# Decoder block on eight cores: stores issued by another engine, layer norm in three steps, output weights of the convolution held on chip

### What is the reference?

```python
# per sequence: h = [16 meta tokens; x] is 2064 x 1024, all weights given
u = rms_norm(h, pre_mix_g)
p = u @ w_in                                   # 1024 -> 7168: a, gate, q, k, v, two branch gates
g_conv, g_attn = split(sigmoid(p[..., o4:] + gate_b))
y = depthwise_conv(a * sigmoid(gate), dw_w) + dw_b        # causal, width 31
y_conv = silu(layer_norm(y, ln_g, ln_b)) @ w_conv_out
# attention, 16 heads of 64, queries in blocks of 128, mask s < t:
z = q @ k.T / 8;  r = reversed cumsum of softplus(z)
y_attn = (exp(z - r) @ v) @ w_attn_out
h = h + rms_norm((g_conv * y_conv + g_attn * y_attn) @ w_o, post_mix_g)
u = rms_norm(h, pre_ffn_g)
h = h + rms_norm((silu(u @ Wa) * (u @ Wb)) @ w_ffn_out, post_ffn_g)   # d_ff = 2816
```

### What does the change do?

- YS, GS, LO and the stores of the attention output (YO, before part of YV) are issued by ScalarE, which also writes the tiles they store, and are held back in a list `stores` that is emptied after the next Z, or when a buffer is needed. TS is issued by SyncE.
- Layer norm: LD of a group, which needs GpSimd's root, stands one block later than the group's `ls`, just ahead of the next `ls`; `lb` comes one block, and the silus (LS) two blocks after `ls`. Three yg buffers, two dg buffers, statistics in two sets of columns.
- w_conv_out is loaded once into wco (16 KB per partition); there is one ycs in place of two, and four gcL in place of three. A gate load waits for the store of four products before, and is issued behind the product after that one. The script has 24 GAP elements of cost 1.0 in place of 2.
- The 24 casts of w_o and w_ffn_in stand at units 18, 22, ... 110, before at units 16 to 39.

```diff
@@ ln_script
-    s = [("GL", 0), ("GL", 1), ("LL", 0), ("LL", 1)] + gate()
-    for G in range(NG + 1):
-        if G < NG:
-            s += gate() + [("LC", G), ("LQ", G)]
-        if G:
-            s += [("LS", G - 1, c) for c in range(4)]
-        s += gate() if len(gates) > 1 and G < NG else []
-        if G:
-            s += [("LS", G - 1, c) for c in range(4, 8)]
-            if G + 1 < NG:
-                s.append(("LL", G + 1))
-        if G < NG:
-            s += pieces_of(("ls", G)) + gate() + pieces_of(("lb", G))
-            if gates and len(gates) > 3 * (NG - 1 - G):
-                s += gate()
+    s = [("GL", 0), ("GL", 1), ("LL", 0), ("LL", 1), ("LL", 2)] + gate() + gate()
+    for b in range(NG + 2):
+        n = max(0, len(gates) - 3 * max(0, NG + 1 - b))
+        if 2 <= b:
+            s += [("LS", b - 2, c) for c in range(4)]
+        if b < NG:
+            s += [("LC", b), ("LQ", b)]
+        s += gate() if gates else []
+        if 2 <= b:
+            s += [("LS", b - 2, c) for c in range(4, 8)]
+            if b + 1 < NG:
+                s.append(("LL", b + 1))
+        if b < NG:
+            s += pieces_of(("ls", b))
+        for _ in range(min(len(gates), 2 + (n > 2))):
+            s += gate()
+        if 1 <= b <= NG:
+            s += pieces_of(("lb", b - 1))
+        s += [] if gates else [("GAP",)]
@@ co_script
-    s = [("CL", 0), ("CL", 1)] + [("RL", n) for n in range(3)] + [("GAP",), ("GAP",)]
+    s = [("CL", 0)] + [("RL", n) for n in range(4)] + [("GAP",)] * 6
     for g in range(4):
         for f in range(KC):
             s += pieces_of(("co", g, f))
-        if g + 2 < 4:
-            s.append(("CL", g + 2))
+        if g < 3:
+            s += [("CL", g + 1)] + [("GAP",)] * 6
@@ make_plan, flush6 and flush5
+        waiting = [x[0] for x in stores]
+        if waiting.count("GS") > 1 or (job[0] == "cv" and "YS" in waiting):
+            plan.extend(stores)
+            stores.clear()
         plan.append(("E6", job))
         if job[0] == "cv":
-            plan.append(("YS", job))
+            stores.append(("YS", job))
         elif job[0] == "gt":
-            plan.append(("GS", job))
+            stores.append(("GS", job))
...
         if job[0] == "ls":
             plan.append(("LP", job[1]))
-            plan.append(("LD", job[1]))
         if job[0] == "co":
             plan.append(("TS", job))
-            if 8 * job[1] + job[2] + 3 < 32:
-                plan.append(("RL", 8 * job[1] + job[2] + 3))
+            n = 8 * job[1] + job[2]
+            if 1 <= n <= 28:
+                plan.append(("RL", n + 3))
+
+    def flush_stores():
+        plan.extend(stores)
+        stores.clear()
@@ make_plan, emit and the loop over the units
+                if job[0] == "ls" and job[1]:
+                    plan.append(("LD", job[1] - 1))
+                if job == ("lb", NG - 1):
+                    plan.append(("LD", NG - 1))
...
         if el[0] == "LS" and el[2] == KC - 1:
-            plan.append(("LO", el[1]))
+            stores.append(("LO", el[1]))
...
             plan.append(("Z", u, c))
+            flush_stores()
             for _ in range(n6):
                 flush6()
             while yv:
-                plan.append(("YV", yv.pop(0)))
+                k = yv.pop(0)
+                plan.append(("YV", k))
+                stores.append(("YO", k))
...
-    CASTS.setdefault(16 + _k, []).append(_k)
+    CASTS.setdefault(18 + 4 * _k, []).append(_k)
@@ gpsimd; YS, GS, LO and YO stand in the scalar block and TS in the sync block, with the waits that they had
                 elif kind == "RL":
                     n = it[1]
                     g, f = n // 8, n % 8
-                    if n >= 3:
-                        e.wait_ge(f5_mm, mm_n[("co", (n - 3) // 8, (n - 3) % 8)])
-                    e.dma_start(out=ring[n % 3][:], in_=wslab(w_conv_out[:, 128 * f:128 * f + 128])).then_inc(ld_rg[n % 3], 16)
-                    if n >= 3:
-                        e.wait_ge(st_t1[n % 3], 16 * (n // 3))
-                    e.dma_start(out=gcL[n % 3][:], in_=gt_d[g, :, f, :]).then_inc(ld_rg[n % 3], 16)
+                    if n >= 4:
+                        e.wait_ge(st_t1[n % 4], 16 * (n // 4))
+                    e.dma_start(out=gcL[n % 4][:], in_=gt_d[g, :, f, :]).then_inc(ld_rg[n % 4], 16)
@@ tensor
-                            n = 8 * g + f
-                            if piece == 0:
-                                e.wait_ge(ld_rg[n % 3], 32 * (n // 3 + 1))
-                                if f == 0:
-                                    e.wait_ge(ld_ycs[g % 2], 16 * (g // 2 + 1))
-                            w, ws, src, us = ring[n % 3], slice(0, 128), ycs[g % 2], slice(0, 512)
+                            if piece == 0 and f == 0:
+                                e.wait_ge(ld_wco, 32)
+                                e.wait_ge(ld_ycs, 16 * (g + 1))
+                            w, ws, src, us = wco, slice(128 * f, 128 * f + 128), ycs, slice(0, 512)
```

More of the change, by code:

```diff
@@ L161, in make_plan @@
     plan = []
-    pend6, pend5 = [], []
+    pend6, pend5, stores = [], [], []
     def flush6():
         job = pend6.pop(0)
+        waiting = [x[0] for x in stores]
+        if waiting.count("GS") > 1 or (job[0] == "cv" and "YS" in waiting):
+            plan.extend(stores)
+            stores.clear()
         plan.append(("E6", job))
         if job[0] == "cv":
-            plan.append(("YS", job))
+            stores.append(("YS", job))
         elif job[0] == "gt":
-            plan.append(("GS", job))
+            stores.append(("GS", job))
         elif job[0] == "pv" and job[2] == 4 and 0 < job[1] + 1 < NP:
@@ L198, in emit @@
                 flush5()
+            flush_stores()
+        if el[0] == "XS":
+            flush_stores()
         if el[0] == "P" and el[2] == 0:
@@ L344, in make_plan @@
         flush6()
-    plan += [("YV", k) for k in yv]
+    for k in yv:
+        plan += [("YV", k), ("YO", k)]
+    flush_stores()
     u = NU - 1
@@ L487, in build_program @@
     gaw = [sb("gaw%d" % i, [128, KC, 128], BF16, RG + 28672 + 2048 * i) for i in range(2)]
[L488 to L495, removed]
+    yg = [sb("yg%d" % i, [128, KC, 128], F32, RG + 4096 * i) for i in range(3)]
+    lnb = [sb("lnb%d" % i, [128, KC, 128], BF16, RG + 12288 + 2048 * i) for i in range(2)]
+    dg = [sb("dg%d" % i, [128, 256], F32, RG + 16384 + 1024 * i) for i in range(2)]
+    yst = [sb("yst%d" % i, [128, KC, 128], BF16, RG + 24576 + 2048 * i) for i in range(2)]
+    wco = sb("wco", [128, KC, D], BF16, RG)
+    ycs = sb("ycs", [128, KC, 512], BF16, RG + 16384)
+    gcL = [sb("gcL%d" % i, [128, 512], F32, RG + 24576 + 2048 * i) for i in range(4)]
     wat = sb("wat", [128, KC, D], BF16, QP)
@@ L573, in build_program @@
         cast_f = sem("cast_f")
-        ld_yg = [sem("ld_yg%d" % i) for i in range(2)]
+        ld_yg = [sem("ld_yg%d" % i) for i in range(3)]
         ln_cp = sem("ln_cp")
@@ L581, in build_program @@
         st_ycs = [sem("st_ycs%d" % i) for i in range(2)]
-        ld_ycs = [sem("ld_ycs%d" % i) for i in range(2)]
-        ld_rg = [sem("ld_rg%d" % i) for i in range(3)]
-        st_t1 = [sem("st_t1_%d" % i) for i in range(3)]
+        ld_ycs = sem("ld_ycs")
+        ld_wco = sem("ld_wco")
+        ld_rg = [sem("ld_rg%d" % i) for i in range(4)]
+        st_t1 = [sem("st_t1_%d" % i) for i in range(4)]
         ld_wat = sem("ld_wat")
@@ L752, in _ @@
                         e.wait_ge(st_sg[1], 16 * sg_stores[1])
-                        for r in range(3):
-                            e.wait_ge(st_t1[r], 16 * (11, 11, 10)[r])
+                        for r in range(4):
+                            e.wait_ge(st_t1[r], 16 * 8)
                         e.wait_ge(st_ya[0], 16 * 30)
@@ L762, in _ @@
                     mix_load(8 * it[1] + it[2] + 4)
+                elif it[0] == "TS":
+                    _, g, f = it[1]
+                    f4 = f % 4
+                    e.wait_ge(ev5, ev_n[it[1]])
+                    e.dma_start(out=t1_d[g, :, f, :], in_=gcL[f4][:]).then_inc(st_t1[f4], 16)
                 elif it[0] == "YV" and it[1] == NU // 2 - 2:
@@ L874, in _ @@
                     e.dma_start(out=wsl3[b][:, :, 128:256], in_=wslab(w_in[:, D + c * 128:D + (c + 1) * 128])).then_inc(ld_w3[b], 16)
[L875 to L881, removed]
                 elif kind == "GL":
@@ L894, in _ @@
                         e.wait_ge(st_y, 32 * 16)
-                    if G >= 2:
-                        e.wait_ge(silu_done, 8 * (G - 1))
+                    if G >= 3:
+                        e.wait_ge(silu_done, 8 * (G - 2))
                     src = y_d[:, 128 * G:128 * G + 128].rearrange("(c p) n -> p c n", p=128)
[L898 to L903, removed]
+                    e.dma_start(out=yg[G % 3][:], in_=src).then_inc(ld_yg[G % 3], 16)
                 elif kind == "CL":
@@ L909, in _ @@
                             e.wait_ge(st_sg[i], 16 * sg_stores[i])
```

(56 more changed lines are left out.)

15 lines of the change are left out of this document (5 added, 10 removed).

### Where does the old version spend its time?

One profiled execution on the slowest core, in us unless ns is written; L12 is line 12 of the kernel. 1 busy time (PEld: TensorE's weight loads), 2 busy tenths in 40 slices (PEclk: granted clock), 3 DMA queues, 4 the chain that ended last, 5 costly groups with the idle time before them and its releaser, 6 DMA issues.

```text
span 2234.8 us, 29473 instructions; the slowest of 8 cores (2169.9 to 2234.8 us)
## 1 busy us (share of the span) xinstructions
PE 1576.4 (71%) x10472; PEld 718.1 (32%) x10472; DVE 1254.4 (56%) x961; ACT 798.4 (36%) x1169; POOL 357.4 (16%) x579
## 2 busy tenths in 40 slices
PE   3664875887879665656655535455579898999998
PEld 2331342343433322232232211112234343444443
DVE  2895895889988755766655644345262223232212
ACT  4642332443434357666776621011022212122111
POOL 3202112111010112112221132230011101010000
PEclk9787997999999877877877667677789999999999
DMA  5569999966674865566544499998878725234230
GB/s 141 104 96 118 112 165 146 148 102 108 107 119 79 113 121 123 105 117 121 110 98 108 111 179 159 190 150 175 250 229 225 204 95 189 92 137 171 90 133 38
DMA packets 488990, 300.49 MB, mean 134 GB/s; under 512 B 418816, under 2 KB 447616, under 8 KB 480656
## 3 DMA queue, kind: packets, MB, share of 16 engines
q1 hardware_dynamic: 349312, 191.10, 38.8%
q0 software_dynamic: 139536, 107.50, 28.2%
HBM read 213.08 MB, written 63.96 MB: 124 GB/s over the span
## 4 chain that ended last, share of the span: by engine, by line
PE 42%; DMA 20%; issue 12%; ACT 10%; DVE 9%; POOL 3%; SPq 3%; ACTq 0%; DVEq 0%; POOLq 0%
PE pp L1399 9%; DMA t_d<-gcL 7%; PE pp L1462 7%; PE pp L1445 6%; PE pp L1449 6%; DVE om L1116 4%; DMA aT<-aw 4%; PE pp L1350 3%; DMA h<-x 2%; SPq L746 2%; ACT L1045 2%; PE pp L1421 2%; DVE aw L1125 2%; PE pp L1287 2%; PE pp L1307 2%
## 5 line engine op out<-in xcount | busy, mean ns | idle before, releaser
L1116 DVE TENSOR_TENSOR_SCAN om<-om,ones 128x144 f32<-128x144 f32 (+15 forms) x256 | 616.9, 2444 | 42.6 <-ACT om L974 42.5
L974 ACT ACTIVATE om<-pp 128x832 f32<-128x832 f32 (+12 forms) x352 | 295.1, 840 | 728.2 <-PE pp L1287 451.6
L1125 DVE TENSOR_TENSOR aw<-om 128x144 bf16<-128x144 f32 (+15 forms) x256 | 321.2, 1296 | 23.9 <-DMA aT<-aw 23.6
L1445 PE MATMUL pp<-u2T,wsl 128*128 128x512 bf16 x704 | 177.5, 398 | 36.8 <-DVE hT L1236 31.6
L1236 DVE TENSOR_TENSOR hT<-pp,sl 128x512 bf16<-128x512 f32 x88 | 60.2, 690 | 239.2 <-PE pp L1449 217.1
L1399 PE MATMUL pp<-uT,gaw 128*128 128x512 bf16 x512 | 158.3, 460 | 50.4 <-ACT sgl L1008 18.9
L1399 PE MATMUL pp<-uT,wsl 128*128 128x512 bf16 (+1 forms) x640 | 141.3, 362 | 63.7 <-DVE ubf L1156 28.0
L1399 PE MATMUL pp<-ycs,ring 128*128 128x512 bf16 x256 | 92.6, 517 | 126.6 <-DMA gcL<-gt_d 119.3
L1399 PE MATMUL pp<-uT,wq 128*128 128x512 bf16 (+1 forms) x576 | 148.9, 403 | 46.4 <-ACT sgl L1008 14.3
L1449 PE MATMUL pp<-u2T,wsl 128*128 128x512 bf16 x704 | 168.4, 382 | 0.0
L1462 PE MATMUL pp<-wfo,hT 128*128 128x512 bf16 x704 | 152.6, 379 | 4.2 <-DVE hT L1236 4.2
(11 more groups left out here) (107 smaller groups left out, 1801.0 us busy)
## 6 DMA issues: line engine op xcount, KB each, us to landing
wsl<-wffin_bf SPq DMA_DIRECT2D x44, 1024.0 KB, 5.4
gt_d<-sgl POOLq DMA_DIRECT2D x64, 256.0 KB, 2.9
wsl<-wo_bf SPq DMA_DIRECT2D x16, 1024.0 KB, 6.6
wffin_bf<-w_ffn_in POOLq DMA_DIRECT2D x22, 512.0 KB, 14.2
xt<-x SPq DMA_DIRECT2D x16, 512.0 KB, 6.8
y_d<-ys POOLq DMA_DIRECT2D x32, 256.0 KB, 4.1
yg<-y_d POOLq DMA_DIRECT2D x16, 512.0 KB, 4.6
ring<-w_conv_out POOLq DMA_DIRECT2D x32, 256.0 KB, 7.1
```

The source lines that it names most:

```text
L974: e.activation(out=om[s][:, :, b + off:b + off + w], in_=ppv(n % 2)[:, :, 0:w], func=AF.Sigmoid, scale=-0.125).then_inc(om_done, 1)
L1116: e.tensor_tensor_scan(out=keys, data0=keys, data1=ones1[:, 0:1].to_broadcast([128, n]), initial=1.0, op0=ALU.mult, op1=ALU.mult).then_inc ...
L1125: e.tensor_tensor(out=aw[u % 3][:, h, b:E], in0=om[u % 3][:, h, b + 1:E + 1], in1=om[u % 3][:, h, b:E], op=ALU.subtract).then_inc(mu_done, 1)
L1445: ins = e.matmul(bank(2 * fi)[:, :], wsl5[b][:, kc, fi * 128:(fi + 1) * 128], u2T[g % 2][:, kc, :], start=kc == 0, stop=kc == KC - 1)
```

### How fast was the old version?

| | |
|---|---|
| time, median of three (lowest to highest) | 2224.13 us (2219.87 to 2224.26) |
| profiled execution: its own time; span of its slowest core | 2236.81 us; 2234.8 us |
| spans of the eight cores in it | 2169.9 to 2234.8 us |
| mean granted TensorE clock | 0.852 to 0.861 |
| busy: TensorE, VectorE, ScalarE, GpSimd | 71%, 56%, 36%, 16% |
| convolution output stage (first gcL load to last store issued) | 1296.8 to 1521.5 us |
| layer-norm and gates stage (first yg load issued to last ycs_d store landed) | 779.0 to 1293.9 us |

### What was predicted before the run?

Prediction: no engine limit; waits on stores and gate loads bound the output stage, GpSimd's blocked queue and late root the layer norm. 85 + 45 + 10 = 140 us, from 2224 to 2084 us, range 2015 to 2160 us.

### Did it help?

The kernel now needs 3.2% less time.

The kernel after takes 2148.87 us (median; 2138.89 to 2156.81), the kernel before 2222.0 us in the same comparison: the ratio is 0.9676, with a 95% interval of 0.9626 to 0.9727, so about 72 us less. The prediction was 2084 us; the direction was right, the time lies inside the stated range (2015 to 2160 us), and the gain is about half of what was forecast. The profiled execution of the kernel after has spans from 2097.8 to 2155.3 us on its cores and a mean granted TensorE clock of 0.860 to 0.876.

A forecast was written before the change was run, and what follows sets the result against it.

The forecast's parts named there:

- the distance of a block: Layer-norm stage: root used one block later, expected with the moved stores to save 45 us, half of TensorE's wait.
- The output stage: Convolution output stage: TensorE's 119.3 us wait for gate loads goes nearly whole, some idle time returning; counted 85 us.
- a chain from store to gate load: Convolution output stage: GpSimd waits 132.0 us for gcL stores before gate loads, TensorE then 119.3 us for those loads.
- an ordinary wait: Convolution output stage: some freed idle time returns once VectorE and TensorE set the pace; allowed for in the 85 us.
- The layer norm: Layer-norm stage: late root costs VectorE 124.6 us and TensorE 93.8 us; half of TensorE's wait counted, 45 us.
- GpSimd's blockade: Layer-norm stage: GpSimd waits 221.5 us before gate stores ScalarE has not written, delaying the root; the change removes it.
- The casts: Spreading the casts relieves the DMA engines early and loads them later, where weight reloads are gone: 10 us.
- The tail: The part after about 1550 us, claimed to stay as it is.
- The way to the other side: Stores on ScalarE and SyncE delay every attention unit by tenths of a microsecond: 2240 us; chance of slower 0.05.

The follow-up runs named there:

- the output part alone: Kernel before plus weights in wco, one ycs, four gcL, t1 stores issued by SyncE, 24 GAP elements: 2157.94 us, ratio 0.9694.

### Why was the prediction right in direction and twice too large?

**What set the measured time.** The kernel became 72 us faster because of the convolution output stage, and no more than that because in the new layer-norm order the silus stand directly behind the spread that they need, and ahead of the copies that the next sums need. With the output part alone in the kernel before it took 2157.94 us (ratio 0.9694, 68 us less); the whole change gave 72 us. All the rest, the moved stores, the layer norm's distance and the spread casts, nets to 4 us, which is within the intervals, because the order inside the layer-norm block takes back about as much as they bring: with one gate product and the two copies put ahead of the silus the kernel took 2098.98 us (ratio 0.9418), and with the old layer-norm order 2090 and 2094 us. The predicted 2084 us are within 10 us of that last kernel, but that is chance: it lacks the distance of a block on which the prediction counted.

**The output stage, predicted at 85 us: its wait was the right one, the size too large.** The prediction said that a chain from store to gate load sets the pace, and that weights on chip, a fourth buffer and an older store would free it. TensorE's 119.3 us for those loads became none on the slowest core, and VectorE waits 12.9 us once. The part alone measured 68 us: 34 in its own stage, 23 in the convolution's and 12 in the layer norm's. In the whole change the stage went from 219 to 187 us in the median of the cores with two attention units more in it; those two are what the convolution's stage lost, 20 us of VectorE's work there and 25 us more in the output stage. The added GAP elements moved them, and how much of the 68 us that dealing brings by itself was not measured. Some of the idle time came back as an ordinary wait, as the prediction said: TensorE waits 39.5 us for VectorE to finish the product before, 7.3 us in the kernel before. What was missed is the wait for ycs, the layer norm's output: with one buffer the load of 1 MB can start only when the last product of the group is done. TensorE waits for the three later loads 27 us on one core and 52 us on the slowest. With these loads left out the kernel took 2135.07 us, 13 to 19 us less than the kernel after. The prediction left this wait out of its sum, though the change's diff shows ycs going from two buffers to one. That 68 and 19 come near 85 proves nothing: the kernel without the loads also moves 3 MB less.

**The layer norm, predicted at 45 us: this step failed.** The prediction said that moving the stores takes away GpSimd's blockade, and the distance of a block the rest. The waits it named did go: in the kernel after, VectorE's wait for the root, 138 us over the stage before, is no longer among the long ones. The stage became only 15 us shorter (528 to 513), and with the output part alone it was already at 516 us, so the layer norm's own changes are worth some 3 us there. VectorE waits as long as before, only for other things. Its three longest waits add up to 193 us in the stage before (138.3 for the root, 35.8 for the sums, 18.6 for the attention's sigmoids) and to 186 us after (77.4 for sigmoids, 68.7 for the spread's product, 40.0 for the sums). Two things were not seen.

First, the blockade was not in the stores alone. With only the stores moved, the kernel took 2220.46 us (ratio 0.9943, some 13 us less than before), and VectorE still waited 121.3 us for the root, because the load of the next yg stood ahead of it in the same queue and waited up to 41.4 us for silus. With the stores moved and three yg buffers in the old order that load waits 24.4 us in all and VectorE 52.0 us for the root, and the stage is 459 us long. The store waits of 221.5 us in the profile before were the wait that came first in the queue; the next was hidden behind it. That the third buffer is what freed the queue is read from these two traces, which differ in the output part, the casts and the second dg buffer as well; it was not run by itself. In the kernel after, the third buffer is used up by the distance: the load again needs the silus just issued and waits 319.9 us in all, and only because the root is needed a block later does nobody wait for it.

Second, the sum took "a block later" as more distance everywhere. It is more between the sums and the spread, but less between the spread and the silus. Before, a gate product and both copies stood between them; after, nothing of the layer norm or of the gates stands between them on ScalarE, while VectorE still has the normalization of 2.4 us to do and sometimes a scan before it, and the copies for the next group's sums stand behind four silus. ScalarE waited 31.8 us for the normalization, changed its function table 104 times in the stage (1283 ns each; 100 times in the kernel before, 90 times with the old order and all else as after), and waited 45.5 us for gate stores, and TensorE waited 43.8 us for the copies. Put ahead of the silus, one gate and the copies gave the stage 47 us back (466 us), with the three steps and the buffers kept. ScalarE's wait for the normalization fell to 2.9 us, TensorE's for the copies to 5.7, and VectorE's three waits to 139 us (73.7 for sigmoids, 37.8 for the spread, 27.6 for the sums). So what came back lies in the waits for the spread and the sums; the wait for sigmoids stayed, and its cause is open. How much of the 47 us is the silus' place and how much the copies' was not separated.

The Trainium skill (ScalarE: Activation LUTs, "What ACT_TABLE_LOAD costs") gives about 1283 ns for a table load, and with a drain about 2.66 us for each switch. The load agrees with the trace to the nanosecond. The drain is not to be seen where ScalarE had work ready, so here a change of table costs 1.28 us: the load at 936.84 us starts 0.02 us after the silu before it ends, and the sigmoid starts at 938.13 us, as the load ends.

**The casts, predicted at 10 us: right within what could be measured.** With the casts put back, the convolution's stage is 527 us in place of 503, the layer norm's 505 in place of 513, and the whole ratio 0.9744 in place of 0.9676, some 15 us; that it eases the early part and loads the later one is as the prediction had it. It is more than it would have been without the moved stores: with the stores alone moved, the convolution's stage grew from 534 to 553 us. The trace of that run shows GpSimd no longer held up by stores there (139.1 us for ys and 279.6 us for yas before, none after), the casts on w_ffn_in taking 31.0 us to land in the median where they took 14.2 us, and TensorE waiting 57.5 us for transposes in place of 41.5 us. With the casts put back in the kernel after they take 41.2 us, with the casts spread 13.9 us. That casts issued without the stores between them crowd one another is the likely cause; no run changes it alone. Stores and casts together are worth 8 us there: 503 us, against 511 with the output part alone.

**The tail, predicted as unchanged: right.** What follows the output stage takes 702 us before and 703 us after.

**The way to the other side.** The prediction feared that stores on ScalarE would delay every unit. The stores themselves cost little (0.33 us of ScalarE's queue each for a gate, 0.54 us of GpSimd's before). With the stores alone moved the kernel did not become slower; its convolution's stage did, by 19 us, but with the casts spread as well that is gone. The Trainium skill (Trainium Kernel Development and Optimization, "Key Constraints") says that the DMAs issued from several engines run on the same 16 DMA engines, and that issuing from several at once only saves the sequencer's issue time. The 13 us of that run don't test this, as a queue that was freed of waiting and one that was freed of issuing look the same in its time.

**The sum.** 140 us were added up from 85 us for the gate loads' wait, 45 us for the root's and 10 us for the casts. The two waits are real in the profile before, but nothing was set against them for the waits that the change adds: the reload of ycs, and the silus right behind their spread and ahead of the copies. The first measured 13 to 19 us; the order of silus and copies in the block measured 50 to 57 us.

### What carries over to other kernels?

When a step is moved a block later, measure both of its distances, to its producer and to its consumer: an engine that walks one common list waits at the consumer just as well, and what stands behind it in the list is late too, here the copies for the next sums. When the head of an in-order queue is freed, look for the next wait in the same queue before counting the gain; here stores and a buffer load stood one behind the other, and taking away the first alone brought 13 us. And when a buffer is given up for another (ycs for wco), the wait for its reload belongs into the sum: 13 to 19 us here.

### What was not expected of the hardware?

- Over a third of ScalarE's busy time in the layer-norm stage is table loads: 104 loads of 1283 ns, 133 us of 362 us, since silus and sigmoids alternate with the units. The old order with the units dealt as after needs 90, the kernel before 100.
- Transposing DMAs on SyncE's queue are held up by large loads that run beside them: two of them take 26.11 us of the queue beside the second ycs load and two take 23.59 us beside the loads of w_attn_out (issued at 1379.99 us), and the t1 stores issued by SyncE wait behind them. The median of one in the kernel before is 1.64 us, the longest 8.07 us. Without the later ycs loads no two take more than 7.55 us in that stage until w_attn_out is loaded, and there two take 17.61 us. The lines, from the timeline of the kernel after:

```profile
1289.49 26.11 SPq L771 DMA_TRANSPOSE aT<-aw  x2
...
1379.84 23.59 SPq L771 DMA_TRANSPOSE aT<-aw  x2
```

- The dealing of the same work to other units changed a stage that was not touched: with the output part alone the layer-norm stage went from 528 to 516 us.
